# One tap of a four-tap convolution moved from VectorE to ScalarE and GpSimd, in a kernel of two decoder blocks

### Which function is being tuned?

```python
def causal_dwconv(x, w):                      # CONV_K = 4
    k = w.shape[0]
    return lax.conv_general_dilated(x, w[:, None, :], window_strides=(1,), padding=[(k - 1, 0)],
                                    dimension_numbers=("NWC", "WIO", "NWC"),
                                    feature_group_count=x.shape[-1])

def gated_deltanet_group(qkv, z, b_raw, a_raw, conv_w, a_log, dt_bias, norm_w):
    qkv = jax.nn.silu(causal_dwconv(qkv, conv_w)).astype(f32)
    q, k, v = jnp.split(qkv, [GDN_HEADS * GDN_DK, 2 * GDN_HEADS * GDN_DK], axis=-1)
...
def second_block(...):
    u = rmsnorm_2(h, attn_norm_w[l])
    proj = u @ w_in[l]
    gq, gk, gv, gz, gb, ga, fq, fk, fv, ff = jnp.split(proj, IN_SPLITS, axis=-1)
    o_gdn = gated_deltanet_group(jnp.concatenate([gq, gk, gv], axis=-1), gz, gb, ga, ...)
    o_fox = forgetting_attention_group(fq, fk, fv, ff, fgate_b[l])
    h = h + jnp.concatenate([o_gdn, o_fox], axis=-1) @ w_out[l]
```

### What was edited?

ScalarE makes the first tap too: the tile, shifted by three tokens, times the first weight, into one of two buffers in `Pf` that the tiles take by turns. GpSimd adds this buffer to the result that holds the last tap, and VectorE adds the two middle taps where it added three. GpSimd's addition for a tile stands in its program behind the product with the roots of the next tile. ScalarE writes a buffer again only when the addition of two tiles before is done.

```diff
--- before.py
+++ after.py
@@ -592,6 +592,10 @@
         GATE_ROWS = Pf[0:16, 0:TM]
         negc = ctx.enter_context(nc.sbuf_tensor("negc", [P, TM], BF16))[:, :]
         of_head_3 = ctx.enter_context(nc.sbuf_tensor("of_head_3", [P, FH], BF16))[:, :]
+        def first_tap(jj):
+
+            return Pf[:, (1 + jj % 2) * TM:(2 + jj % 2) * TM]
+
         negc_parts = R[0:FH, R3 + 8 * TM + 1536:R3 + 9 * TM + 1536].bitcast(BF16)
 
         def value_cols(j, c):
@@ -1784,12 +1788,16 @@
                 c0 = R1 + GIN_TILES[jj] * RAW_W + 3
                 main.free(act.copy(R[:, c0:c0 + TM], wait(main, ("gin", jj))[:, 0:TM]), ("gin", jj))
 
-            def conv_last_tap(jj):
+            def conv_taps(jj):
                 j = GIN_TILES[jj]
                 act.wait_ge(sem("gin_rooted"), jj + 1)
+                if jj >= 2:
+                    act.wait_ge(sem("conv_added"), jj - 1)
+                act.activation(first_tap(jj), R[:, R1 + j * RAW_W:R1 + j * RAW_W + TM], ACT.Copy,
+                               scale=param("conv_w_2", j))
                 c0 = R1 + j * RAW_W + 3
                 act.activation(R[:, R2 + j * TM:R2 + (j + 1) * TM], R[:, c0:c0 + TM], ACT.Copy,
-                               scale=param("conv_w_2", 36 + j)).then_inc(sem("conv_last_tap"), 1)
+                               scale=param("conv_w_2", 36 + j)).then_inc(sem("conv_taps"), 1)
 
             def soft_exponentials():
                 act.wait_ge(sem("gates_biased"), 1)
@@ -1806,12 +1814,12 @@
                     act.activation(SM["beta"], GATE_ROWS[0:4], ACT.Tanh, scale=0.5).then_inc(sem("beta_tanh"), 1)
                 gin_raw(jj)
                 if jj:
-                    conv_last_tap(jj - 1)
+                    conv_taps(jj - 1)
                 if jj >= 3:
                     conv_tanh(jj - 3)
                 if jj == 10:
                     soft_exponentials()
-            conv_last_tap(11)
+            conv_taps(11)
             act.wait_ge(sem("conv_silu"), 8)
             act.activation(PTb[:, 0:8 * TM], R[:, R2:R2 + 8 * TM], ACT.Square).then_inc(sem("squares"), 1)
             for jj in range(9, 12):
@@ -2280,9 +2288,9 @@
 
             def conv(jj):
                 j = GIN_TILES[jj]
-                dve.wait_ge(sem("conv_last_tap"), jj + 1)
+                dve.wait_ge(sem("conv_added"), jj + 1)
                 y = R[:, R2 + j * TM:R2 + (j + 1) * TM]
-                for k in range(3):
+                for k in (1, 2):
                     ins = dve.scalar_tensor_tensor(y, raw[:, j, k:k + TM], param("conv_w_2", 12 * k + j), y, ALU.mult,
                                                    ALU.add)
                     if k < 2:
@@ -2646,14 +2654,23 @@
             signal(("norm", 5), pool.tensor_tensor(r2, r2, exponent, ALU.pow))
             signal(("norm", 4), pool.tensor_tensor(r1, r1, exponent, ALU.pow))
             wait_read(pool, aux, ("rows", 5))
+            def add_first_tap(jj):
+                pool.wait_ge(sem("conv_taps"), jj + 1)
+                c0 = R2 + GIN_TILES[jj] * TM
+                pool.tensor_tensor(R[:, c0:c0 + TM], R[:, c0:c0 + TM], first_tap(jj), ALU.add).then_inc(
+                    sem("conv_added"), 1)
+
             for jj in range(12):
                 wait_read(pool, main, ("gin", jj))
                 c0 = R1 + GIN_TILES[jj] * RAW_W + 3
                 pool.tensor_tensor(R[:, c0:c0 + TM], R[:, c0:c0 + TM], token_scale, ALU.mult).then_inc(sem("gin_rooted"), 1)
                 if jj == 4:
                     pool.memset(nw[:, :], 0.0).then_inc(sem("query_zeros"), 1)
+                if jj:
+                    add_first_tap(jj - 1)
                 if jj == 7:
                     pool.memset(R[:, R3:R3 + 4 * T], 0.0).then_inc(sem("query_zeros"), 1)
+            add_first_tap(11)
 
             aux.wait(pool, ("ss", 1))
             for c, (t0, n) in enumerate(CHUNKS):
```

### What does the profiler show before the change?

One profiled execution on the slowest core, in us unless ns is written; L12 is line 12 of the kernel. 1 busy time (PEld: TensorE's weight loads), 2 busy tenths in 40 slices (PEclk: granted clock), 3 DMA queues, 4 the chain that ended last, 5 costly groups with the idle time before them and its releaser, 6 DMA issues.

```text
span 971.6 us, 16020 instructions
## 1 busy us (share of the span) xinstructions
PE 956.8 (98%) x6442; PEld 857.4 (88%) x6442; DVE 630.5 (65%) x918; ACT 475.8 (49%) x834; POOL 119.7 (12%) x124
## 2 busy tenths in 40 slices
PE   8999999999999999999999999999999999999997
PEld 8988778878998999998888789989998899999885
DVE  5974457557884655677864477987655666766543
ACT  7335446455545543465554456654434455444432
POOL 1000032010410000101320003312320111111001
PEclk9999999999999999999999999999999999999999
DMA  9735445545556663242015454532011355555551
GB/s 330 281 131 189 158 136 177 183 162 193 179 185 217 252 226 131 94 167 88 1 44 178 169 180 140 173 116 88 1 45 44 130 196 190 202 183 208 178 211 44
DMA packets 23516, 150.55 MB, mean 155 GB/s; under 512 B 3564, under 2 KB 3848, under 8 KB 6168
## 3 DMA queue, kind: packets, MB, share of 16 engines
q1 hardware_dynamic: 23104, 149.39, 44.2%
q10 hardware_dynamic: 344, 0.18, 0.1%
HBM read 148.50 MB, written 1.05 MB: 154 GB/s over the span
## 4 chain that ended last, share of the span: by engine, by line
PE 89%; DVE 6%; ACT 3%; issue 1%; DMA 1%; POOL 0%; SPq 0%; ACTq 0%; POOLq 0%; DVEq 0%
PE psum L723 85%; DVE ring_parts L1984 2%; PE psum L802 1%; DVE R L2286 1%; ACT R L1736 1%; DVE PTb_parts L2257 1%; DMA h<-in_x 1%; PE psum L1444 0%; PE psum L1129 0%; ACT xT_parts L1759 0%; DVE small L2202 0%; ACT high_parts L1559 0%; ACT R L1566 0%; ACT R_parts L1742 0%; DVE R L2296 0%
## 5 line engine op out<-in xcount | busy, mean ns | idle before, releaser
L1984 DVE TENSOR_TENSOR ring_parts<-ring,high_parts 128x1024 fp32r<-128x1024 f32 (+1 forms) x272 | 333.6, 1265 | 157.3 <-ACT high_parts L1559 156.2
L1559 ACT CAST high_parts<-ring 128x1024 fp32r<-128x1024 f32 x268 | 268.2, 1051 | 197.3 <-PE psum L723 160.6
L723 PE MATMUL psum<-xT_parts,high_parts 128*128 128x256 f32 (+1 forms) x1024 | 230.0, 286 | 2.3 <-DVE ring_parts L1984 1.9
L723 PE MATMUL psum<-xT_parts,ring_parts 128*128 128x256 f32 (+1 forms) x704 | 201.8, 287 | 0.0
L723 PE MATMUL psum<-high_parts,R_parts 128*128 128x512 f32 (+1 forms) x592 | 176.9, 373 | 0.0
L723 PEld LDWEIGHTS psum<-xT_parts,high_parts 128*128 128x128 f32 x1024 | 173.6, 190 | 3.7 <-DVE ring_parts L1984 2.3
L723 PE MATMUL psum<-R_parts,high_parts 128*128 128x256 f32 x832 | 156.5, 277 | 0.0
L723 PE MATMUL psum<-high_parts,xT_parts 128*128 128x512 f32 x480 | 155.5, 399 | 0.0
L723 PEld LDWEIGHTS psum<-xT_parts,ring_parts 128*128 128x128 f32 x704 | 133.2, 189 | 0.1
L723 PEld LDWEIGHTS psum<-R_parts,high_parts 128*128 128x128 f32 x832 | 130.6, 188 | 0.0
L723 PEld LDWEIGHTS psum<-high_parts,R_parts 128*128 128x128 f32 (+1 forms) x592 | 104.9, 179 | 20.7
(11 more groups left out here) (330 smaller groups left out, 1125.1 us busy)
## 6 DMA issues: line engine op xcount, KB each, us to landing
ring<-in_weights SPq DMA_DIRECT2D x135, 1024.0 KB, 4.9
h<-in_x SPq DMA_DIRECT2D x4, 256.0 KB, 4.4
ring<-in_weights SPq DMA_DIRECT2D x4, 256.0 KB, 5.6
ring<-in_weights SPq DMA_DIRECT2D x2, 512.0 KB, 7.1
G<-in_gains SPq DMA_DIRECT2D x2, 512.0 KB, 7.5
out<-xn SPq DMA_DIRECT2D x2, 512.0 KB, 2.6
R<-in_ret_tabs SPq DMA_DIRECT2D x1, 768.0 KB, 13.7
tab<-in_tabs SPq DMA_DIRECT2D x1, 663.5 KB, 6.0
```

Of the source, the lines that this page charges most:

```text
L723: return pe.matmul(out, lhsT, rhs, start=first, stop=last, skip_group_check=True)
L1559: act.copy(as_r(hi), value).then_inc(sem("units_high"), 1)
L1984: return dve.tensor_tensor(as_r(value), value, value_of(hi), ALU.subtract)
```

### What were the times without the change?

| | before |
|---|---|
| median of 3 runs | 973.38 us (972.57 to 976.53) |
| profiled execution, its own time | 973.14 us |
| its span in the trace | 971.6 us |
| TensorE matmul, busy | 956.8 us, 98% |
| VectorE, busy | 630.5 us, 65% |
| ScalarE, busy | 475.8 us, 49% |
| GpSimd, busy | 119.7 us, 12% |
| chain that ended last | PE 89%, DVE 6%, ACT 3% |

### What was expected?

The prediction took TensorE and VectorE as full from 592 to 634 us, TensorE paying 1.9 us for VectorE's backlog. Less backlog would save likeliest 1.6 us of 973.4, giving 971.8 us, range 969.6 to 974.2 us.

### Faster or slower?

Change in run time: +0.28%.

| | before | after |
|---|---|---|
| median | 973.90 us (20 runs, 971.88 to 979.08) | 977.21 us (20 runs, 974.17 to 980.23) |
| ratio after to before | | 1.0028, 95% interval 1.0016 to 1.0039 |
| profiled execution, its own time | 973.14 us | 974.55 us |
| its span in the trace | 971.6 us | 973.0 us |
| first matmul of the stage to the matmul behind the long wait | 59.25 us | 61.71 us |

The kernel became slower, by 0.28% in the ratio, about 2.7 us (the two medians lie 3.3 us apart, the means 2.5 us). That is clear of the noise but inside half a per cent.

The account below looks back on a forecast made before the run.

Parts of the forecast that it names:

- the long wait: TensorE's wait for a low half behind VectorE's decay rows, at 646 us: 1.5 us, forecast to shrink to little.
- TensorE pays for VectorE's lateness: From 592 to 634 us VectorE falls behind; TensorE pays 1.9 us in two waits for low halves, nearly all the gain.
- Twelve taps less save VectorE 6.0 us: In the convolution, 12 of 36 taps leave VectorE at 0.50 us each, 6.0 us.
- Each addition may give back up to 0.4 us: GpSimd's 12 additions disturb VectorE, up to 0.4 us of delay each; perhaps 2 to 5 of 6.0 us remain.
- the row it read: Profile row: VectorE's three taps took 2.16 us beside a GpSimd product, 1.57 us undisturbed.
- The chain for one tile grows by about 1.3 us: A scaling and an addition lengthen each tile's chain about 1.3 us; four banks and two units of lead shield TensorE.
- The sum: With 2 to 5 us less backlog at the decay rows, TensorE gains at most 1.9 us, likeliest 1.6 us.
- Slower if GpSimd's additions: Additions held some 3 us by low halves make VectorE wait, half a microsecond per tile: 6 us, 979 us; chance 0.07.

### Why was the prediction wrong?

The forecast was 971.8 us, within 969.6 to 974.2 us: a gain of 1.6 us inside half a per cent. The kernel went from 973.9 to 977.2 us, by the ratio 1.0028 (1.0016 to 1.0039): it moved the other way.

**Main cause.** GpSimd's additions stand between ScalarE's taps and VectorE's, so that VectorE waits for them, and they slow the taps that run beside them. VectorE stood still 8.3 us for them where it had stood still 2.6 us for ScalarE, and its 24 taps took 17.55 us, not the 12.4 us of undisturbed ones (12 x 1.03). So the waiting grew by 5.7 us and the slowing of the taps by 2.6 us, to 5.2 us; before, it was the 2.6 us by which 21.40 us exceed 12 x 1.57. Together that is more than the taps it was spared, 6.0 us by the forecast. VectorE's last SiLU came 2.45 us later, counted from the start of the stage, so its low halves of weights came later, and TensorE's stage grew by 2.46 us. With VectorE no longer waiting for the additions, which GpSimd still made beside it, the stage was 58.63 us against 61.71 us; with the waits kept and a memset as long as an undisturbed addition in the place of each, 58.31 us; with no addition at all, 56.9 us; the kernel before had 59.25 us. (These three kernels leave the first tap out of the result.) Both costs had to come together to make the kernel slower than before.

Not all of the waiting is the additions' doing. With no addition at all VectorE still stood still 5.0 us, for ScalarE's taps, and its taps took 13.34 us. Against that kernel the additions cost 3.3 us of waits and 4.2 us of slower taps. The other 2.4 us of new waits come, as far as the traces tell, with the lighter load and with ScalarE's added scaling: in the trace before, VectorE already waited for ScalarE ahead of the first two tiles (1.40 and 0.94 us), and taps spared there only lengthen the wait.

The sum of VectorE's program up to the last SiLU closes with the two traces: taps 21.40 to 17.55 us, -3.85 us; all its idle time from 593 to 640 us in the trace 3.29 to 8.97 us, +5.68 us; one SiLU that took 1.00 us beside GpSimd in place of 0.43 us, +0.57 us. That makes +2.40 us of the 2.45 us.

Point by point:

- *TensorE pays for VectorE's lateness, 1.9 us in two waits, and that is nearly all there is to gain.* Right. With the additions left out altogether these waits vanished, the stage shrank by 2.4 us and the kernel took 0.9983 of the time before (0.9970 to 0.9997). The stage gained a little more than the idle time shown, since a matmul that waited starts later than its idle time says: at 647.54 us in the trace before, TensorE was idle for 1.54 us, but the matmul started 1.69 us later than the rhythm of those before it would have had it.
- *Twelve taps less save VectorE 6.0 us.* Right as a length: without the additions the taps took 13.34 us against 21.40 us, the 6.0 us and less disturbance besides.
- *Each addition may give back up to 0.4 us, so that 2 to 5 us of the 6.0 us remain.* Right in size, though its working doesn't give it: the row it read shows 0.59 us (2.16 less 1.57), and twelve times 0.4 us would leave 1.2 us. A memset in the place of the additions made the taps 2.54 us shorter, and one SiLU lost 0.57 us: some 3 us given back, 3 us left. Against the kernel with no addition the taps gave back more, 4.2 us.
- *The chain for one tile grows by about 1.3 us, but four banks and two units of lead lie between this and TensorE.* This step failed. The growth is about right (the wait ahead of the first tile's taps went from 1.40 to 2.69 us), but it was priced at nothing, because TensorE's banks and units had slack. But the first to wait is VectorE, whose taps stand in its program ahead of its next low halves: 5.7 us more of idle time on the very engine whose lateness TensorE pays for. The sum counted on 2 to 5 us less backlog and left the waiting out; it was 2.45 us more.
- *Slower if GpSimd's additions, held up for some 3 us by each low half, let VectorE wait at every tile ahead of its next low half, with 6 us passed on.* Right that VectorE would wait there, wrong in the reason, the size and the weight. No addition took more than 1.75 us; the long waits came from the order of the steps on GpSimd and ScalarE (below). VectorE waited in five places, not twelve, and 5.7 us more; the spared taps paid for part of it, and about 2.5 us reached TensorE. It was given a chance of 0.07, for a loss of over half a per cent; the actual loss lies between that and no change.

**How the waiting grew.** Each addition stands in GpSimd's program behind the next tile's product, which waits for ScalarE's copy of the next bank. Near the fourth tile a memset of 0.95 us stood in front as well; with the addition put ahead of it the stage fell by 0.85 us. The fourth tile's taps come before the emptying of the gates' bank, ScalarE's transfers wait for that, and its later copies wait behind them; with that bank emptied two tiles earlier, ScalarE's wait there fell from 3.2 to 0.7 us and the stage by 1.1 us. So the delay went round: VectorE to ScalarE, to GpSimd and back to VectorE.

**What stays open.** The two costs were measured apart in the sum over the stage, in one trace of each kernel; how much each single wait or collision is worth was not. The two better orders, tried one at a time, left the stage at 60.62 and 60.86 us, still above the 59.25 us of before; whether both together, or another order, would make the change pay was not tried.

### What carries over to other kernels?

When work moves off a late engine to others that feed it, price the new wait as well as the spared work: here 6.0 us of work was spared, 5.7 us of idle time was added and about 3 us went into collisions. And work spared on an engine where it waits for its feeder gains nothing: with no addition at all 2.4 us of the saving still became waiting. Slack in the buffers of the last consumer says nothing about the engine in between, whose program has other work behind the wait. An engine of in-order steps gives its latency to everything that stands behind it, so look at what its program holds ahead of the new step, small clears and transfers included.

### What did the runs show of the hardware?

A GpSimd memset didn't slow VectorE's taps (1.03 us for two, beside a memset of 0.77 us), while an addition of that length did (1.53 us for two beside an addition alone, 1.92 us beside a product and an addition). Which GpSimd instruction stands beside VectorE matters, not only how long it is.

The spread of the runs before goes with TensorE's granted clock: of 35 runs from 971.6 to 979.1 us, six with a mean granted clock of 0.999 have a median of 972.0 us, thirteen with 0.994 one of 975.4 us, three with 0.992 one of 979.0 us. In the profiled execution of before, TensorE waited 1.23 us up to 665.12 us, and behind it the clock fell from 2.4 to 1.2 GHz (slices of 3 us of the trace; busy time of PE, PEld, DVE, ACT and POOL, then the granted clock, 1.00 for 2.4 GHz):

```profile
663.00:666.00 3.00, 1.77 (x22) 1.60 (x21) 3.00 (x5) 0.00 (x0) 1.90 (x2) 1.00 0.09 36
666.00:669.00 3.00, 3.00 (x17) 2.88 (x16) 2.83 (x9) 1.53 (x2) 0.00 (x0) 0.58 0.00 0
```

In that of after the same wait was 1.24 us long, and the clock stayed at 2.4 GHz:

```profile
666.00:669.00 3.00, 1.76 (x22) 1.59 (x20) 3.00 (x5) 0.00 (x0) 1.89 (x2) 1.00 0.10 38
669.00:672.00 3.00, 3.00 (x26) 2.88 (x25) 2.83 (x9) 1.53 (x2) 0.00 (x0) 1.00 0.00 0
```

Between the matmuls that end two waits (665.12 to 739.58 us before, 668.10 to 741.00 us after) the same work took 74.46 and 72.90 us, 1.56 us apart. In the trace with the addition out of the chain the clock also fell behind the long wait for a low half (1.21 us long; granted clock 0.50 from 652 to 655 us), while in that of after it stayed at 1.00 behind the same wait of 1.61 us. Why it falls behind a wait in one execution and not in another, these runs don't show.
